# Moving six of the 32 long-convolution groups within the order of TensorE's work, in a two-layer hybrid trunk

## The reference, cut to what the change touches

Layer 0 (stick-breaking attention beside pooling) is not touched. The change lies in layer 1, in the 31-tap depthwise convolution over 1024 channels, the LayerNorm's sums over its output, and the SiLU gate's projections.

## Time and profile before

| what | value |
|---|---|
| time before, median of 3 runs | 2155.26 us (2154.51 to 2156.33) |
| the profiled execution, its own time | 2153.8 us |
| its span, core 3, the slowest | 2152.5 us |
| spans of the 8 cores | 2143.5 to 2152.5 us |
| TensorE (PE) matmul busy | 2105.3 us, 98% of the span |
| VectorE (DVE) / ScalarE (ACT) / GpSimd (POOL) busy | 46% / 30% / 28% |
| share of TensorE in the chain that ended last | 94% |

### The profile page before, as it was taken

How to read it: one execution, slowest core, us unless ns; L and a number is a source line. 1 busy time by engine, 2 the same in 40 slices (tenths; PEclk the granted TensorE clock), 3 DMA queues, 4 the chain that set the end, 5 groups by cost and what they waited for, 6 DMA issues and landing times.

```text
span 2152.5 us, 35385 instructions; the slowest of 8 cores (2143.5 to 2152.5 us)
## 1 busy us (share of the span) xinstructions
PE 2105.3 (98%) x12496; PEld 1088.0 (51%) x12496; DVE 989.9 (46%) x1190; ACT 636.2 (30%) x1298; POOL 605.4 (28%) x651
## 2 busy tenths in 40 slices
PE   5999999999999999999999999999999999999998
PEld 3544566666666444444445555544444444444443
DVE  5500177777777678434443433456333323222222
ACT  4511255555554311233332222444000000012221
POOL 0000066666666401133322433400000000003333
PEclk9999999999999999999999999999999999999999
DMA  9441065556566427676663324474311112354444
GB/s 269 126 69 30 7 94 93 96 93 90 91 95 95 81 40 130 170 191 187 188 179 110 106 78 110 100 192 159 79 40 40 40 40 51 68 117 156 147 147 157
DMA packets 211549, 234.13 MB, mean 109 GB/s; under 512 B 159665, under 2 KB 186801, under 8 KB 195633
## 3 DMA queue, kind: packets, MB, share of 16 engines
q1 hardware_dynamic: 188242, 160.05, 27.1%
q0 software_dynamic: 23136, 71.83, 20.2%
HBM read 215.58 MB, written 50.33 MB: 124 GB/s over the span
## 4 chain that ended last, share of the span: by engine, by line
PE 94%; DMA 3%; issue 1%; DVE 1%; ACT 1%; POOL 0%; SPq 0%; ACTq 0%; DVEq 0%; POOLq 0%
PE ps L443 60%; PE ps L634 10%; PE ps L715 10%; PE ps L522 5%; PE ps L567 3%; PE ps L536 3%; PE ps L654 2%; PE ps L594 1%; DMA wg<-w0g 1%; PE ps L545 1%; PE ps L455 1%; DMA dz<-dt 1%; DMA xq<-x 1%; DMA ATt<-At 0%; DMA R<-xn 0%
## 5 line engine op out<-in xcount | busy, mean ns | idle before, releaser
L443 PE MATMUL ps<-R,w1s 128*128 128x512 bf16 x2048 | 442.2, 379 | 0.0
L1301 POOL TENSOR_TENSOR At<-Cr 128x512 bf16<-128x512 f32 (+3 forms) x320 | 289.3, 912 | 270.6 <-DVE Cr L999 253.9
L443 PE MATMUL ps<-R,wg 128*128 128x512 bf16 x1536 | 338.8, 381 | 0.0
L443 PEld LDWEIGHTS ps<-R,w1s 128*128 128x128 bf16 x2048 | 200.4, 98 | 241.6
L443 PE MATMUL ps<-R,wh 128*128 128x512 bf16 x1024 | 251.4, 379 | 0.3 <-issue 0.2
L443 PEld LDWEIGHTS ps<-R,wg 128*128 128x128 bf16 x1536 | 149.8, 98 | 176.8 <-issue 3.0
L443 PE MATMUL ps<-R,w1c 128*128 128x512 bf16 x1024 | 226.2, 381 | 0.5 <-DMA R<-xn 0.5
L999 DVE TENSOR_TENSOR_SCAN Cr<-ps,Cr,msk 128x512 f32<-128x512 f32 (+2 forms) x192 | 207.9, 1083 | 30.5 <-ACT ps L790 11.2
L790 ACT ACTIVATE ps<-ps 128x512 f32<-128x512 f32 (+3 forms) x320 | 165.1, 521 | 153.3 <-PE ps L536 152.6
L999 DVE TENSOR_TENSOR_SCAN Cr<-ps,msk 128x512 f32<-128x512 f32 (+3 forms) x128 | 143.1, 1119 | 106.8 <-ACT ps L790 88.7
L634 PE MATMUL ps<-R,R 128*128 128x512 bf16 x768 | 168.5, 379 | 0.0
(11 more groups left out here) (132 smaller groups left out, 1998.3 us busy)
## 6 DMA issues: line engine op xcount, KB each, us to landing
xr<-x SPq DMA_DIRECT2D x16, 1024.0 KB, 7.0
x1s<-xr SPq DMA_DIRECT2D x16, 1024.0 KB, 4.9
w1s<-w1s POOLq DMA_DIRECT2D x8, 2048.0 KB, 13.7
xr<-x1s SPq DMA_DIRECT2D x16, 1024.0 KB, 6.8
out<-xr SPq DMA_DIRECT2D x15, 1024.0 KB, 4.7
wh<-w0h POOLq DMA_DIRECT2D x32, 384.0 KB, 5.3
xt<-x SPq DMA_DIRECT2D x8, 1024.0 KB, 14.8
xq<-x SPq DMA_DIRECT2D x8, 1024.0 KB, 16.2
```

What stands on the lines that cost most here:

```text
L443: ins = T.matmul(banks[b], lhsT=w[:, dc, c0:c0 + 128], rhs=src[:, dc, tg * 512:(tg + 1) * 512], start=(dc == 0), stop=(dc == 15))
L1301: G.tensor_tensor(out=At[t % 5][:, 0:n], in0=C[:, 512 * c:512 * c + n], in1=C[:, 512 * c + 1:512 * c + 1 + n], op=SUB).then_inc(sub_done, 1)
```

```diff
--- before.py
+++ after.py
@@ -111,6 +111,16 @@
             n[s["id"] % 8] += 16
             out[s["id"]] = n[s["id"] % 8]
     return out
+
+
+def convs_behind(c, k):
+
+    if c == 7 or k == 0 or (c, k) == (1, 1):
+        return ()
+    if (c, k) == (1, 2):
+        return (0, 1)
+    gg = 4 * (c - 1) + k - 1
+    return (gg, gg + 1) if k == 3 else (gg,)
 
 
 def plan_fills():
@@ -193,10 +203,8 @@
     for c in range(1, 8):
         for k, tg in enumerate((3, 2, 1, 0)):
             glu(c, tg)
-            if c < 7 and k > 0:
-                f.add(("cv", 4 * (c - 1) + k - 1), 6 + (k - 1) % 2)
-        if c < 7:
-            f.add(("cv", 4 * (c - 1) + 3), 7)
+            for gg in convs_behind(c, k):
+                f.add(("cv", gg), 6 + gg % 2)
     for g in range(4):
         f.add(("cv", 24 + g), 6 + g % 2)
     for c in range(8):
@@ -205,9 +213,9 @@
                 f.add(("ln", 0), 6)
                 f.add(("ln", 1), 7)
             f.add(("h", c, tg), turn(0, 6))
-        if c == 0:
-            for g in range(4):
-                f.add(("cv", 28 + g), 6 + g % 2)
+            if c == 0 and tg < 3:
+                for gg in (28,) if tg == 2 else (29,) if tg == 1 else (30, 31):
+                    f.add(("cv", gg), 6 + gg % 2)
     for c in range(8):
         for tg in (3, 2, 1, 0):
             for j in range(4):
@@ -659,10 +667,8 @@
             for c in range(1, 8):
                 for k, tg in enumerate((3, 2, 1, 0)):
                     glu(c, tg)
-                    if c < 7 and k > 0:
-                        conv(4 * (c - 1) + k - 1)
-                if c < 7:
-                    conv(4 * (c - 1) + 3)
+                    for gg in convs_behind(c, k):
+                        conv(gg)
             for g in range(4):
                 conv(24 + g)
             for c in range(8):
@@ -685,9 +691,9 @@
                                            start=(e == 0), stop=(e == E - 1))
                         ins.then_inc(full[b], 1)
                     proj(("h", c, tg), wg1[c % 3], 0, R1, tg)
-                if c == 0:
-                    for g in range(4):
-                        conv(28 + g)
+                    if c == 0 and tg < 3:
+                        for gg in (28,) if tg == 2 else (29,) if tg == 1 else (30, 31):
+                            conv(gg)
 
 
             for c in range(8):
@@ -1144,10 +1149,8 @@
             for c in range(1, 8):
                 for k, tg in enumerate((3, 2, 1, 0)):
                     glu(c, tg)
-                    if c < 7 and k > 0:
-                        build_w(4 * (c - 1) + k - 1 + 3)
-                if c < 7:
-                    build_w(4 * (c - 1) + 3 + 3)
+                    for gg in convs_behind(c, k):
+                        build_w(gg + 3)
             for gg in range(24, 32):
                 build_w(gg + 3)
 
@@ -1411,9 +1414,11 @@
                     behind_fill(("h", c, 0))
                     load(wg1[c % 3][:], w1g[c + 3], wg1_ch[c % 3])
 
+            conv(28)
+            conv(29)
             gate_next(0)
-            for g in range(4):
-                conv(28 + g)
+            conv(30)
+            conv(31)
             load(w1st[0][:], w1s[0], w1s_in[0])
             for c in range(1, 8):
                 gate_next(c)
```

## The result

| | before | after |
|---|---|---|
| median of 6 runs each | 2155.8 us | 2148.8 us |
| ratio, 95% interval | | 0.9962 (0.9950 to 0.9974) |
| the profiled execution, its own time | 2153.8 us | 2146.0 us |
| its span, slowest core | 2152.5 us (core 3) | 2144.8 us (core 5) |
| spans of the 8 cores | 2143.5 to 2152.5 us | 2137.4 to 2144.8 us |

The kernel became faster by 0.38%, some 8 us; 6.0 us had been forecast. Now and then an execution of any kernel told of here ran with a lowered clock on one die and took 2204 to 2576 us; two of the six after did, and without these two the median after is 2147.3 us; ratios, and the medians given for the experiments, leave such executions out.

What follows compares the result with a forecast made beforehand. TensorE sets the time where the change acts, except for two waits; 2.4 us (first wait) + 2.6 us (second wait) + 1.0 us (clock) = 6.0 us off 2155.3 us gives 2149.3 us, range 2147.0 to 2152.0 us.

Steps and rivals of the forecast that it cites:

- What bounds the kernel: Around the change in layer 1, TensorE works without a break but for two waits, 2.4 and 2.9 us; only these move the end.
- The first wait, for Z: Chunk 1, loads of Z out of dz: convolution 0 comes about 7 us later, behind the loads; 2.4 us go.
- The second wait, for the sums acs: Ahead of the LayerNorm's reduction: GpSimd has only the adds of convolutions 30 and 31 left; 2.6 of 2.9 us go.
- The clock: Behind both waits on core 3: clock dips mostly vanish, up to 1.5 us each, counted as 1 us in all.
- The other side: GpSimd's sums or Wd's rebuilding come late between projections, TensorE stalls, second wait stays: about 2159 us; slower given 0.04.

## Why the prediction was right, and where it was short

The main cause of the gain of 8 us (ratio 0.9962, interval 0.9950 to 0.9974): TensorE, which sets the end, no longer stands idle at two places of layer 1, and no longer runs behind them at a lower clock. Moving convolution 0 behind one more product pair, alone, took 4.5 us off the median of the slowest core and 2.9 us off the mean span of the cores; spreading 28 and 29 among the projections, with GpSimd's load of gate weights moved behind its sums of 29, alone took off 3.6 and 4.1 us. For the slowest core neither ratio is clear of 1 (0.9986, interval 0.9958 to 1.0013, and 0.9991, 0.9959 to 1.0024); the mean spans, with errors of 0.3 to 0.4 us, are. When both idle times of the kernel before are filled with useless matmuls it gains 3.3 us, so about 3.3 us of the gain are clock (by the interval of that run, 1.7 to 8.4 us). The rest, near 5 us, is idle time, as in the trace of core 3: 2.4 us at the first place and 2.5 us at the second.

**What bounds the kernel.** The forecast said that TensorE is without a break there but for two waits, so that only these can move the end. That held on average: over the two stretches around the waits the mean core became 6.3 us shorter, and its whole span 6.6 us. On single cores the rest of the span changed by up to 5.0 us from one execution to the other. The chain that ended last ran through TensorE for 94% of the span before (core 3) and 86% after (core 5), with TensorE busy for 98% of it both times.

**The first wait, for Z.** Forecast: convolution 0, one product pair or about 7 us later, comes well behind the loads, and 2.4 us go. It came 4 us later than before on core 3 (1144.25 against 1140.27 us: a pair's 6.9 us less the wait and the gap behind it), and the wait vanished from all eight cores. Before it had been 0.9 to 2.7 us by core; the 2.4 us were right for the slow cores 3 and 6. The stretch around it, from the store of dt's first chunk to the first gate matmul, took 227.0 to 230.4 us before, by core, and 225.8 to 226.0 us after.

**The second wait, for the sums acs.** Forecast: GpSimd will have only the adds of convolutions 30 and 31 left, and 0.3 us of 2.9 us remain. Measured, 0.45 us remain on every core: on core 3 the last acs ended at 1373.64 us, 0.2 us behind TensorE's projection, and the reduction began at 1373.90. The backlog of adds was the right reason, but the forecast left out what lets GpSimd begin early, the move of its own weight load. With TensorE in the new order and that load put back ahead of the sums, GpSimd could not begin on 28 and 29, had eight adds of 1.25 to 1.29 us ahead of it when convolution 30 was already running, and TensorE waited 4.2 us, longer than the 2.9 us before; 0.8 us of gain were left of 8. So placing the convolutions earlier on TensorE gains nothing by itself at this place. Nor would moving the load alone, by an estimate from the trace before: there the load ended at 1370.91 us and the first add, of convolution 28, began only at 1372.02. Both have to move together. The forecast's working also takes the eight adds before the change to end at 1381.05 us; that is the end of the seventh, the last acs, for which TensorE waits, and the eighth ends at 1382.26. Its result does not hang on this.

**The clock.** Forecast: the dips behind the waits mostly vanish, 1.0 us in all. The dips vanished, but this is the term of the sum (2.4 + 2.6 + 1.0 us) that was mis-sized: filling the waits with matmuls gave 3.3 us, three times as much. The granted clock had been 0.62 and 0.58 for 4 us behind the two waits on core 3, and is 1.00 after. Core 3 lost 4.3 us at the first place, of which 2.4 us was the wait, and 5.5 us at the second, where the cores without a dip lost 2.9 us: 1.9 + 2.6 = 4.5 us of clock, where the forecast had up to 1.5 us a dip. Over the eight cores it is 0.7 + 0.9 = 1.6 us on average, and the fillers took 1.8 us off the mean span. The forecast discounted the dips because not every core shows both; but the time is that of the slowest core. Each of the three slowest cores of the profiled execution before (0, 3 and 6) had at least one dip and a wait for Z of 2.4 us or more, and the slowest, core 3, had both dips. The part that the forecast did not see lies in the LayerNorm's reduction: its eight f32 matmul instructions took 2.05 + 1.91 us at the lower clock (core 3 before) and 1.10 + 1.10 us at full clock. That the dips come from the waits and not from those f32 matmuls is shown by the fillers: the same reduction ran in 1.10 + 1.10 us on all eight cores once TensorE had worked up to it, and the kernel took 2151.9 us against 2155.2 us.

The Trainium skill, "TensorE: Matmul & The Clock Gate", section "HAM oscillation — how this bites in real kernels", describes the same pattern, a group of matmuls that starts cold because TensorE waited ahead of it. The traces here agree in the pattern: the granted clock was 0.58 to 0.62 behind the waits of core 3 and 1.00 when the waits were gone or filled. The kernel that the Trainium skill tells of there waits some 3 to 5 us each time; here 2.4 us were enough on cores 3 and 6, while on core 0 a wait of 2.7 us left the clock at 1.00.

**The other side.** The feared outcome, spread stalls because GpSimd's sums or the rebuilding of Wd come late between projections, did not occur. VectorE's ten multiplications for Wd ran from 1347.41 to 1363.48 us on core 3, and convolution 28 began at 1357.97 us with no more than 0.17 us of idle time ahead of its weight load. Its other half, that the second wait stays, does occur when GpSimd's load is put back ahead of its sums: that wait was 4.2 us and the kernel took 2154.4 us, with no other new stall over 0.3 us.

The forecast time of 2149.3 us stands against a median of 2148.8 us over all six executions, within its range of 2147.0 to 2152.0 us. That they are so close is luck: the median of the four executions on which the ratio rests, 2147.3 us, lies only just inside the range. The fair comparison is the gain, 6.0 us forecast against 8 measured, short by the undersized clock.

## What to carry to other kernels

When one engine is busy without a break and another adds up its results, look at where the adder's queue stands when the sum is needed, and at what that engine waits for in its own program between the parts: a single load with a wait can hold up work that is long ready. Price a short stall of TensorE by the stall and by what the next groups take at the lower clock, on the core that ends last, not on the average core. A cheap test of whether a clock dip hangs on a stall is to fill the stall with matmuls that are overwritten.

## What was not expected of the hardware

Adding 24 useless matmuls to the kernel before made it 3.3 us faster (ratio 0.9977, interval 0.9961 to 0.9992).

Waits of nearly the same length did not always bring the clock down. Before the change core 0 waited 2.7 us for Z and kept 1.00, while cores 3 and 6 waited 2.4 us and fell to 0.62 and 0.58; behind the wait of 2.9 to 3.0 us for acs cores 0 to 3 dipped and 4 to 7 did not; behind the wait of 4.2 us, with GpSimd's load put back ahead of its sums, all eight did. What decides it below that is left open.

GpSimd's adds took longer in the stretch in which VectorE built Wd: on core 3 of the kernel after, from 1347.41 to 1363.48 us, all but the first of them took 1.84 to 1.87 us, and the seven behind it 1.25 to 1.28 us. The Trainium skill, "GPSIMD Engine Reference", section "2. Architecture", says that GpSimd's read and write ports to SBUF are shared with VectorE, which fits, though no run here took VectorE's work away alone, so the cause is not shown. It costs nothing in the kernel after, since the slow adds are those of the early convolutions.
